# One level of Strassen's scheme in the dense feed-forward of a two-layer decoder trunk

## The diff under test

The gate and up slabs, and the down slabs, are computed by one level of the Strassen-Winograd scheme. A slab's rows are taken as pairs of 128-row blocks (even, odd), its 256 columns as two halves, the 320 tokens as two halves of HT = 160. For each pair of row blocks seven products of a 128x128 block with 160 tokens replace the four of a 128x128 block with 320 tokens. Three of the seven use blocks of the slab as they are, four use sums of blocks that VectorE writes to `wsum` (two buffers). The token side likewise has three sums (`usum`, `hsum`), and a fourth overwrites a quarter of `u` or `hid`. The products gather in three PSUM banks for each slab (for the down projection: for each pair of output tiles), and VectorE combines them: into `ffs` or `hid`, or into `h`. The silu now reads SBUF in place. The down projection has 12 slabs (8, 8 and 6 row blocks) in place of 13.

```diff
-DOWN = [(0, 0, 8), (0, 8, 15), (0, 15, 22), (1, 0, 8), (1, 8, 15), (1, 15, 22), (2, 0, 8), (2, 8, 15), (2, 15, 22),
-        (3, 0, 6), (3, 6, 12), (3, 12, 17), (3, 17, 22)]
+DOWN = [(s, k0, min(k0 + 8, FT)) for s in range(4) for k0 in range(0, FT, 8)]
+HT = T // 2
...
+        free_a, free_b, free_c = FT * T, xring0, N_MIX - 13 * NT + 2 * KT * T
+        wsum = [mix[:, o:o + 2048].rearrange("p (a j c) -> p a j c", a=4, j=4) for o in (free_b, free_a)]
+        half = HT * FT // 2
+        hsum = [mix[:, o:o + half].rearrange("p (j t) -> p j t", t=HT) for o in (free_a + 2048, free_b + 2048, free_c)]
+        ffs = [mix[:, o:o + 2 * T].rearrange("p (f t) -> p f t", f=2) for o in (free_b + 2048 + half, N_MIX - 2 * T)]
+        brf = BR[:, :, :, :].rearrange("p a q t -> p (a q t)")
+        usum = [brf[:, 640 * i:640 * (i + 1)].rearrange("p (j t) -> p j t", t=HT) for i in range(3)]
+        comb = brf[:, 1920:1920 + 4 * HT].rearrange("p (i t) -> p i t", i=4)
+        GATE_BANKS, UP_BANKS = (Q0[:, 0, :], Q0[:, 1, :], Q2[:, 1, :]), (PJ[:, 0, :], PJ[:, 1, :], Q2[:, 0, :])
+        DOWN_BANKS = ((Q1[:, 0, :], Q1[:, 1, :], Q2[:, 1, :]), UP_BANKS)
+        def quarters(x, j0, j1):
+            even, odd = x[:, 2 * j0:2 * j1:2, :], x[:, 2 * j0 + 1:2 * j1:2, :]
+            return even[:, :, 0:HT], even[:, :, HT:T], odd[:, :, 0:HT], odd[:, :, HT:T]
...
                 def swiglu(n3):
-                    for c in range(CH):
-                        for up in range(2):
-                            n = n3 + 2 * c + up
-                            take(n)
-                            Q = ((Q0, Q1), (PJ, Q2))[c % 2][up]
-                            if c >= 2 and not up:
-                                pe.wait_ge(ff_dve, c - 1)
-                            if c == 0 and up:
-                                pe.wait_ge(ple_ev, 8 * (l + 1))
-                            for j in range(2):
-                                last = linear(n, j, Q[:, j, 0:T], u, norm=None if c or up or j else 3 * l + 1)
-                            last.then_inc(slab_done, 1)
-                    pe.wait_ge(ff_dve, CH)
+                    def seven(i, banks, x, sums, j0, j1, norm, ready):
+                        n = n3 + i
+                        take(n)
+                        w, ws = slab(n), wsum[i % 2]
+                        b11, t3, b21, b22 = quarters(x, j0, j1)
+                        t1, t2, t4 = [a[:, j0:j1, :] for a in sums]
+                        a, b, c = banks
+                        first, end = j0 == 0, 2 * j1 == x.shape[1]
+                        def run(out, opens, closes, lhs, rhs, odd=None):
+                            for j in range(j1 - j0):
+                                if odd is not None:
+                                    u_ready(norm, 2 * j)
+                                last = mmul(out, lhs(j), rhs[:, j, :], start=(opens and first and j == 0),
+                                            stop=(closes and end and j == j1 - j0 - 1))
+                            return last
+                        run(a[:, 0:HT], True, False, lambda j: w[:, 2 * j, 0:128], b11, 0)
+                        run(a[:, HT:T], False, False, lambda j: w[:, 2 * j + 1, 0:128], b21, 1)
+                        pe.wait_ge(w_sums, 4 * i + 1)
+                        pe.wait_ge(*ready(1))
+                        run(b[:, HT:T], True, False, lambda j: ws[:, 0, j, :], t1)
+                        pe.wait_ge(w_sums, 4 * i + 2)
+                        pe.wait_ge(*ready(2))
+                        run(b[:, T:T + HT], False, False, lambda j: ws[:, 2, j, :], t3)
+                        pe.wait_ge(w_sums, 4 * i + 3)
+                        pe.wait_ge(*ready(3))
+                        run(a[:, T:T + HT], False, True, lambda j: ws[:, 1, j, :], t2)
+                        pe.wait_ge(w_sums, 4 * i + 4)
+                        run(c[:, 0:HT], True, True, lambda j: ws[:, 3, j, :], b22)
+                        pe.wait_ge(*ready(4))
+                        run(b[:, 0:HT], False, True, lambda j: w[:, 2 * j + 1, 128:256], t4).then_inc(slab_done, 1)
+                    for i in range(2 * CH):
+                        if i >= 2:
+                            pe.wait_ge(combined, i - 1)
+                        seven(i, (GATE_BANKS, UP_BANKS)[i % 2], u, usum, 0, KT // 2, None if i else 3 * l + 1,
+                              lambda k: (u_sums, k))
+                    pe.wait_ge(ple_ev, 8 * (l + 1))
                     for d, (s, k0, k1) in enumerate(DOWN):
-                        n = n3 + FT + d
-                        take(n)
-                        Q = (PJ, Q2)[s % 2]
-                        if k0 == 0 and s >= 2:
-                            pe.wait_ge(dn_dve, 2 * s - 2)
-                        for j in range(2):
-                            last = linear(n, j, Q[:, j, 0:T], hid, k0, k1, start=(k0 == 0), stop=(k1 == FT))
-                        last.then_inc(slab_done, 1)
+                        pe.wait_ge(ff_dve, k1 // 2)
+                        if k0 == 0:
+                            if s < 2:
+                                pe.wait_ge(combined, 2 * CH - 1 + s)
+                            else:
+                                pe.wait_ge(dn_dve, 2 * s - 2)
+                        seven(2 * CH + d, DOWN_BANKS[s % 2], hid, hsum, k0 // 2, k1 // 2, None, lambda k: (ff_dve, k1 // 2))
...
                 if l == 0:
                     for c in range(CH):
-                        act.wait_ge(slab_done, n3 + 2 * c + 1)
-                        if c >= 2:
-                            act.wait_ge(ff_dve, c - 1)
-                        av(ffs[:, c % 2], (Q0, PJ)[c % 2][:, :, 0:T], ACT.Silu).then_inc(ff_act, 1)
+                        act.wait_ge(combined, 2 * c + 1)
+                        av(ffs[c % 2], ffs[c % 2], ACT.Silu).then_inc(ff_act, 1)
                 else:
                     act.wait_ge(*rt_pe.at(0, "utok"))
                     for t, (t0, t1) in enumerate(TT):
...
+                n3 = BASE[l] + N_PROJ + N_GATED + N_OUT + 1
+                def sums(i):
+                    n = n3 + i
+                    dve.wait_ge(slab_in[n % R], 16 * (n // R + 1))
+                    if i >= 2:
+                        dve.wait_ge(slab_done, n - 1)
+                    p = 4 if i < 2 * CH else (DOWN[i - 2 * CH][2] - DOWN[i - 2 * CH][1]) // 2
+                    w, ws = slab(n), wsum[i % 2][:, :, 0:p, :]
+                    even, odd = w[:, 0:2 * p:2, :], w[:, 1:2 * p:2, :]
+                    v.tensor_tensor(ws[:, 0], even[:, :, 128:256], odd[:, :, 128:256], ALU.add).then_inc(w_sums, 1)
+                    v.tensor_tensor(ws[:, 2], even[:, :, 0:128], even[:, :, 128:256], ALU.subtract).then_inc(w_sums, 1)
+                    dve.wait_ge(w_sums, 4 * i + 1)
+                    v.tensor_tensor(ws[:, 1], ws[:, 0], even[:, :, 0:128], ALU.subtract).then_inc(w_sums, 1)
+                    dve.wait_ge(w_sums, 4 * i + 3)
+                    v.tensor_tensor(ws[:, 3], odd[:, :, 0:128], ws[:, 1], ALU.subtract).then_inc(w_sums, 1)
+                if l == 0:
+                    sums(0)
                 norm(3 * l + 1)
-                n3 = BASE[l] + N_PROJ + N_GATED + N_OUT + 1
...
                 if l == 0:
-                    for c in range(CH):
-                        dve.wait_ge(ff_act, c + 1)
-                        dve.wait_ge(slab_done, n3 + 2 * c + 2)
-                        v.tensor_tensor(hid[:, 2 * c:2 * c + 2, :], ffs[:, c % 2], (Q1, Q2)[c % 2][:, :, 0:T], ALU.mult).then_inc(ff_dve, 1)
-                    for t in range(8):
-                        if t % 2 == 0:
-                            last_d = max(d for d, x in enumerate(DOWN) if x[0] == t // 2)
-                            dve.wait_ge(slab_done, n3 + FT + last_d + 1)
-                        v.tensor_tensor(h[:, t, :], h[:, t, :], (PJ, Q2)[t // 2 % 2][:, t % 2, 0:T], ALU.add).then_inc(dn_dve, 1)
+                    done = [0]
+                    def token_sums(x, sums_, j0, j1, sem_, at_):
+                        b11, b12, b21, b22 = quarters(x, j0, j1)
+                        t1, t2, t4 = [a[:, j0:j1, :] for a in sums_]
+                        v.tensor_tensor(t1, b12, b11, ALU.subtract).then_inc(sem_, 1)
+                        v.tensor_tensor(b12, b22, b12, ALU.subtract).then_inc(sem_, 1)
+                        dve.wait_ge(sem_, at_ + 1)
+                        v.tensor_tensor(t2, b22, t1, ALU.subtract).then_inc(sem_, 1)
+                        dve.wait_ge(sem_, at_ + 3)
+                        return v.tensor_tensor(t4, b21, t2, ALU.subtract)
+                    def middle(banks):
+                        a, b, c = banks
+                        v.tensor_copy(comb[:, 3, :], a[:, 0:HT]).then_inc(wino, 1)
+                        done[0] += 1
+                        dve.wait_ge(wino, done[0])
+                        v.tensor_tensor(comb[:, 2, :], comb[:, 3, :], a[:, T:T + HT], ALU.add).then_inc(wino, 1)
+                        done[0] += 1
```

(51 more changed lines are left out.)

## What the kernel has to compute

```python
D_MODEL = 1024
D_FF = 2816
def swiglu(x, wg, wu, wd):
    return (jax.nn.silu(x @ wg) * (x @ wu)) @ wd

for l in range(DEPTH):          # DEPTH = 2
    mix, new = mixer_block(rmsnorm(h, g_mix[l]), st, wl, lb_all[l])
    h = h + mix
    u = rmsnorm(h, g_ffn[l])
    if l % 2 == 0:
        h = h + swiglu(u, w_ff_gate, w_ff_up, w_ff_down)
    else:
        h = h + moe_swiglu(u, w_router, w_ex_gate, w_ex_up, w_ex_down)
    pg = jax.nn.sigmoid(rmsnorm(h, g_ple[l]) @ w_ple_gate[l])
    h = h + pg * (p[l] @ w_ple[l])
```

## Where the time went without the edit

| | before |
|---|---|
| median of 3 runs | 2373.72 us (2367.26 to 2374.87) |
| time of the profiled execution | 2368.56 us |
| its span | 2366.7 us |
| TensorE matmul (PE) busy | 2226.0 us (94%) |
| TensorE weight load (PEld) busy | 1511.8 us (64%) |
| VectorE (DVE) busy | 571.7 us (24%) |
| ScalarE (ACT) busy | 414.2 us (18%) |
| chain that ended last | PE 90%, DVE 6%, ACT 2%, DMA 1% |

### Its profile

The page is one execution under the profiler, slowest core; times in us unless marked ns, Lnnn a source line. Parts: engine busy times, 40 slices in busy tenths (PEclk is TensorE's granted clock), DMA queues, the critical chain, the costliest instruction groups (busy, mean ns, idle before and its releaser), DMA issues.

```text
span 2366.7 us, 51280 instructions
## 1 busy us (share of the span) xinstructions
PE 2226.0 (94%) x23758; PEld 1511.8 (64%) x23758; DVE 571.7 (24%) x1226; ACT 414.2 (18%) x869; POOL 24.8 (1%) x48
## 2 busy tenths in 40 slices
PE   7998999889999999998999888999999999999987
PEld 5766667556776766766667556666566666666555
DVE  4443454321000024443454322001000010000103
ACT  3312532011000013212532012111101111110111
POOL 0000000000000000000000000000000000000000
PEclk9999999799999999999999798999999999999989
DMA  6221112143333334221112134898898989889850
GB/s 246 90 72 64 55 69 87 67 155 117 125 123 115 135 110 151 74 83 54 54 69 87 68 148 160 312 362 329 343 347 310 377 317 356 327 330 361 308 227 23
DMA packets 64556, 426.49 MB, mean 180 GB/s; under 512 B 7792, under 2 KB 10096, under 8 KB 20304
## 3 DMA queue, kind: packets, MB, share of 16 engines
q1 hardware_dynamic: 60224, 409.66, 46.1%
q0 software_dynamic: 3424, 12.76, 1.4%
q10 hardware_dynamic: 688, 0.72, 0.1%
HBM read 415.54 MB, written 7.58 MB: 179 GB/s over the span
## 4 chain that ended last, share of the span: by engine, by line
PE 90%; DVE 6%; ACT 2%; DMA 1%; issue 1%; DVEq 0%; ACTq 0%
PE PJ L551 32%; PE Q L1084 17%; PE Q L551 8%; PE Q L1112 5%; PE Q L1113 5%; PE Q L1085 3%; PE PJ L648 3%; PE Q L563 2%; PE Q L1130 2%; PE Q L1061 2%; PE Q L536 1%; DMA ring<-in_slabs_dram 1%; PE Q L810 1%; PE Q L558 1%; PE PJ L1093 1%
## 5 line engine op out<-in xcount | busy, mean ns | idle before, releaser
L551 PE MATMUL PJ<-u,ring 128*128 128x320 f32 x2400 | 695.2, 446 | 42.2 <-DMA ring<-in_slabs_dram 20.3
L551 PEld LDWEIGHTS PJ<-u,ring 128*128 128x128 f32 x2400 | 462.4, 195 | 248.2 <-issue 38.7
L1084 PE MATMUL Q<-ring,mix 128*32 128x256 f32 (+1 forms) x4224 | 292.6, 361 | 0.9 <-ACT mix L1540 0.9
L1085 PE MATMUL Q<-mix 128*32 128x256 f32 (+1 forms) x1344 | 283.1, 363 | 0.0
L1084 PEld LDWEIGHTS Q<-ring,mix 128*32 128x32 f32 x4224 | 168.0, 110 | 80.2 <-DVE mix L2230 12.3
L1085 PE MATMUL Q<-ring,mix 128*32 128x256 f32 (+1 forms) x960 | 199.2, 362 | 0.0
L2230 DVE TENSOR_TENSOR mix<-mix,Q 128x256 f32<-128x256 f32 (+1 forms) x72 | 28.7, 399 | 674.0 <-PE Q L1085 389.0
L1084 PE MATMUL Q<-mix 128*32 128x256 f32 (+1 forms) x2688 | 191.0, 364 | 0.5 <-issue 0.5
L1085 PEld LDWEIGHTS Q<-mix 128*32 128x32 f32 x1344 | 141.4, 109 | 10.5
L551 PE MATMUL Q<-u,ring 128*128 128x320 f32 x544 | 147.4, 432 | 0.0
L1084 PEld LDWEIGHTS Q<-mix 128*32 128x32 f32 x2688 | 104.9, 109 | 65.6 <-DVE mix L2230 8.3
(11 more groups left out here) (390 smaller groups left out, 2235.1 us busy)
## 6 DMA issues: line engine op xcount, KB each, us to landing
ring<-in_slabs_dram SPq DMA_DIRECT2D x123, 1024.0 KB, 4.8
ring<-in_xslabs_dram SPq DMA_DIRECT2D x110, 1024.0 KB, 7.2
mix<-in_xslabs_dram SPq DMA_DIRECT2D x106, 1024.0 KB, 7.6
ring<-in_xslabs_dram SPq DMA_DIRECT2D x38, 768.0 KB, 5.6
mix<-in_xslabs_dram SPq DMA_DIRECT2D x26, 768.0 KB, 6.2
sts<-in_st_ssd_dram POOLq DMA_DIRECT2D x2, 1024.0 KB, 8.2
out_ssd_s_dram<-sts POOLq DMA_DIRECT2D x2, 1024.0 KB, 4.1
cst<-in_cst_dram SPq DMA_DIRECT2D x1, 1678.0 KB, 14.8
```

The costliest lines, as they stand in the source:

```text
L551: last = mmul(out, w[:, k - k0, j * 128:(j + 1) * 128], rhs[:, k, :], start=(start and k == k0), stop=(stop and k == k1 - 1))
L1084: mmul(out[TW * t:TW * t + TW, :], xg[:, k, TW * t:TW * t + TW], wa[:, k, :], start=(k == 0), stop=(k == KT - 1))
L1085: last = mmul(out[3 * TW:, :], xg[:, k, TW * a:TW * a + TW], wb[:, k, :], start=(k == 0), stop=(k == KT - 1))
```

## On the chip

New time over old: 0.986, so faster.

| | before | after |
|---|---|---|
| median of 3 runs | 2373.72 us | 2337.97 us (2335.62 to 2342.97) |
| time of the profiled execution | 2368.56 us | 2342.97 us |
| its span | 2366.7 us | 2340.9 us |
| PE busy | 2226.0 us | 2199.3 us |
| PEld busy | 1511.8 us | 1568.8 us |

The ratio of after to before is 0.986, with a 95% interval of 0.9823 to 0.9898: between 24 and 42 us faster. Fewer columns made TensorE's busy time 26.7 us smaller although it holds more records (24550 against 23758), and VectorE took on 150 us of work in a stage where it had been nearly idle.

What follows compares the result with a forecast made beforehand. TensorE was taken to set the time of layer 0's dense feed-forward. Stage -34, end +3, wait before the down projection -1 and VectorE waiting +1 gave -31 us: 2343 us, range 2330 to 2364.

Steps and rivals of the forecast that it cites:

- A 160-column record costs half a 320-column one: Layer 0 dense feed-forward on TensorE: a 160-column matmul record costs about 0.135 us, against 0.269 us for 320 columns.
- a floor set by the weight load: TensorE weight loads: 96-column records at 0.112 us show a minimum set by the load, below the 0.135 us of 160 columns.
- The way in which the change would have lost: Load adds 0.032 us per short TensorE record: 0.165 us each, stage 305 us, kernel about 2397 us; slower had chance 0.09.
- The stage, 34 us less: Layer 0 dense feed-forward: 132 x 14 records at 0.1355 us take 250 us instead of 284, 34 us less.
- wait of 0.98 us ahead of the down projection: TensorE's wait before the down projection in layer 0, taken off as about 1 us saved.
- VectorE fits: Layer 0 feed-forward: VectorE's additions take 13 us per pair of slabs against 15 us of TensorE, so they should fit.
- The microsecond or two of waiting: Waiting expected with VectorE's additions in the layer 0 feed-forward, put into the sum as +1 us.
- The end grows by 3 us: End of the layer 0 feed-forward: last combination takes about 3.7 us where two additions of 0.49 stood, +3 us.
- The total, -31 forecast: Whole kernel: 31 us less, to 2343 us; faster by over 0.3% had chance 0.86.

## Looking back

### Why the prediction was right, and where it was off

**The main cause.** The medians are 35.75 us apart, and the profiles show 31.1 us of it in the dense feed-forward of layer 0 and the stretch right behind it. TensorE is busy there almost without a break before and after, and it now streams seven quarter products in place of eight: 1848 records of 160 columns at 0.1359 us are 251.1 us, where 1056 records of 320 columns at 0.2692 us were 284.3 (a matmul is two records). With only the cut from 320 to 160 columns made, and all eight quarter products kept, a record cost the same 0.1359 us and the stage took 291.6 us against 288.9. So what was saved is the eighth of the columns, and no other part of the change is needed for it.

**A 160-column record costs half a 320-column one.** This was the step that all hung on, and it was forecast from the 96-column matmuls: they took 0.112 us a record where their columns alone would take 0.081, which was read as a floor set by the weight load, and so below what 160 columns need. Forecast 0.1355 us, measured 0.1359. With the products cut to 80 columns a record cost 0.1117 us and the stage took 476.3 us, and matmuls of the kernel before with the same size of weights and only 8 columns cost 0.111 us a record, while with 64x64 weights they cost 0.028: the load is a floor, and what it holds up is hidden behind 160 columns but not behind 80 or 96. The way in which the change would have lost, 0.032 us of load on each short record and 2397 us, was ruled out by that.

**The stage, 34 us less.** From 288.9 to 254.6 us, 34.3 less. This includes the wait of 0.98 us ahead of the down projection, which the prediction took off separately and which is gone.

**VectorE fits.** Right in its result, mis-sized in its terms. VectorE's additions were costed at 13 us for each 15 us of TensorE; VectorE works 11.2 of 15.2 us. The terms were sums of the durations of single operations. In the changed kernel two weight sums that don't depend on each other start 0.60 us apart though each lasts 0.68, so that four take 2.6 us with their waits, where 2.8 us without any had been put in, and the six operations of a combination take 2.1 us with their waits, where 2.3 us without had been put in; the token sums take 1.1 us and not 1.4. The microsecond or two of waiting that was put in did not come: TensorE waits for VectorE nowhere in the stage. With four blocks read in place of the sums VectorE's share of a window fell from 73% to 43%, and TensorE's records and the stage's 254.6 us stayed. With twice the sums VectorE was busy 97.66 of 100 us and the stage took 8 us more. So the change has about 4 us of VectorE's time to spare in each pair of slabs, and no more.

**The end grows by 3 us.** It grew by 3.2, but not as forecast. The prediction had one term, a last combination of 3.7 us against two additions. That combination took 2.9 us (822.01 to 824.94), and as ScalarE needs only the first tile of `h` from it to start, it delayed TensorE by 2.04 us (3.12 us idle against 1.08). The other 1.15 us was not foreseen: the four norm matmuls that follow took 2.50 us where they had taken 1.35. While they ran the granted clock was 0.50 of full speed (1.2 GHz), against 1.00 (2.4 GHz) before:

```profile
849.51:850.86 1.35, 1.35 (x4) 0.67 (x4) 0.00 (x0) 0.34 (x1) 0.00 (x0) 1.00 0.67 218
```

in the kernel before, and in the changed one:

```profile
825.09:827.59 2.50, 2.50 (x4) 1.18 (x4) 0.00 (x0) 0.35 (x1) 0.00 (x0) 0.50 0.40 167
```

Two errors of opposite sign met in the sum, so that its closeness to the measured 3.2 us is luck.

**The total, -31 forecast, -35.75 measured.** In the two profiles the stage with its end is 31.1 us shorter (295.3 to 264.1). The interval of the ratio, 24 to 42 us, holds both numbers. The kernel with the weight sums cut away, whose stage is as long as the changed one's, gives a narrower one: 2340.45 against 2372.71 us, 32.3 us less (27 to 36). So the forecast of -31 us meets what the profiles show of the stage with its end, where its term for the end was right by luck; the 5 us between the forecast time of 2343 us and the median of 2337.97 us are within the scatter of these runs and are not explained further. The rest of the profiled spans differs by +7.9 us ahead of the stage and -2.5 us behind it, in code that the change all but leaves alone and with other granted clocks. The time of a stage of a few per cent is read from the stage; the time of the whole carries some microseconds that have nothing to do with it.

### What to carry to other kernels

A scheme that trades multiplications for additions pays on TensorE as long as the shorter matmuls stay above the weight load's floor, here 0.112 us a record of float32 with a 128x128 block of weights: look in the trace for the shortest matmuls that already run back to back and compare their time with what their columns ask. Halving tokens from 320 to 160 was nearly free (2.6 us of 289); a second level, with 80 columns in each product, was not run, but by these prices it would run into the floor: 7 x 0.1117 us is more than the 4 x 0.1359 us of the four products that it replaces. And count the additions on the engine that is to hide them by the time from start to start, not by the durations, and let it run ahead: a lead of a few microseconds lets an engine that is 6% too slow go unnoticed for 70 us.

### What the runs showed of the hardware

- Weight loads ran back to back behind matmuls on the same rows of the array: with 160 columns one load of 128x128 lasts 0.190 us on record, one starts every 0.136 us, and TensorE has no gap. The Trainium skill ("TensorE: Matmul & The Clock Gate", "The mechanism") says that a load overlaps matmuls in flight "only when row_grp differs", though a few lines above it also lets a load into the background weight buffer be pulled ahead. Here all 128 rows are used by every matmul, and the measurement decides: the load was hidden, and the first sentence does not hold for it as it stands.
- The clock after a short idle time is not given by its length. After the last slab TensorE idled 3.12 us in the changed kernel, in the one with the sums cut away and in the one with the sums doubled. The four norm matmuls behind took 2.50, 2.50 and 1.35 us, the first two at the lower level of 1.2 GHz, the last at 2.4 GHz. The windows over that stretch, idle time included, show it:

```profile
822.00:828.60 6.60, 2.50 (x4) 1.18 (x4) 3.26 (x10) 1.40 (x3) 0.00 (x0) 0.69 0.49 159
```

of the changed kernel (mean clock 0.69), and of the one with the sums doubled (0.86), followed by the four matmuls alone:

```profile
826.40:833.00 6.60, 1.35 (x4) 0.67 (x4) 4.41 (x10) 1.40 (x3) 0.00 (x0) 0.86 0.45 159
829.50:830.85 1.35, 1.34 (x4) 0.67 (x4) 0.00 (x0) 0.35 (x1) 0.00 (x0) 1.00 0.74 310
```

- One wait of TensorE costs more than it shows. In the kernel with the sums doubled, the 8 records behind each wait of 0.64 us started 0.80 us later than they would have in an unbroken stream, since records overlap, and took 1.35 us and not 1.25; a pair grew by 0.9 us.
